# Seven folded k-block pairs instead of six in the down products of two MLPs

**Trace summary.** The page is one execution under the profiler, slowest core; times in us unless marked ns, Lnnn a source line. Parts: engine busy times, 40 slices in busy tenths (PEclk is TensorE's granted clock), DMA queues, the critical chain, the costliest instruction groups (busy, mean ns, idle before and its releaser), DMA issues.

```text
span 1611.4 us, 25720 instructions
## 1 busy us (share of the span) xinstructions
PE 1598.8 (99%) x9277; PEld 1349.0 (84%) x9277; DVE 1285.6 (80%) x1895; ACT 967.8 (60%) x1470; POOL 94.2 (6%) x119
## 2 busy tenths in 40 slices
PE   9999999999999999999999999999999999999998
PEld 7888888887678888888888888888888888778886
DVE  5987898875968889788885767878878788778888
ACT  7743655455866555666555636665576656866654
POOL 1441000011000000100001000000010000100000
PEclk9999999999999999999999999999999999999999
DMA  9322554573125545555466444554655555235553
GB/s 334 136 102 106 200 191 178 215 296 123 61 79 201 191 183 210 193 186 196 172 243 263 177 163 183 183 185 180 235 183 182 192 195 213 105 140 199 183 186 127
DMA packets 41523, 292.84 MB, mean 182 GB/s; under 512 B 4928, under 2 KB 4960, under 8 KB 7008
## 3 DMA queue, kind: packets, MB, share of 16 engines
q1 hardware_dynamic: 40032, 283.05, 48.0%
q0 software_dynamic: 1264, 8.41, 1.5%
q10 hardware_dynamic: 144, 0.26, 0.0%
HBM read 290.65 MB, written 1.05 MB: 181 GB/s over the span
## 4 chain that ended last, share of the span: by engine, by line
PE 95%; DVE 2%; ACT 2%; issue 1%; POOL 0%; POOLq 0%; DVEq 0%; ACTq 0%
PE ps L791 27%; PE ps L797 14%; PE ps L755 11%; PE ps L757 11%; PE ps L766 11%; PE ps L852 3%; PE ps L856 3%; PE ps L853 3%; PE ps L877 1%; PE ps L1295 1%; PE ps L1090 1%; PE ps L1091 1%; PE ps L1099 1%; PE ps L1617 1%; PE ps L1603 1%
## 5 line engine op out<-in xcount | busy, mean ns | idle before, releaser
L2516 DVE TENSOR_TENSOR w_lo<-raw,w_hi 128x1024 fp32r<-128x1024 f32 x460 | 549.6, 1220 | 89.8 <-ACT w_hi L1789 89.2
L1789 ACT ACTIVATE w_hi<-raw 128x1024 fp32r<-128x1024 f32 x459 | 462.3, 1037 | 124.8 <-PE ps L766 105.6
L791 PE MATMUL ps<-h_both,w_hi 128*128 128x512 f32 x1920 | 461.5, 391 | 0.4 <-DVE h_both L2596 0.3
L791 PEld LDWEIGHTS ps<-h_both,w_hi 128*128 128x128 f32 x1920 | 352.1, 188 | 69.8 <-issue 1.7
L797 PEld LDWEIGHTS ps<-h_both,w_lo 128*128 128x128 f32 x1920 | 247.7, 191 | 10.3
L797 PE MATMUL ps<-h_both,w_lo 128*128 128x256 f32 x1920 | 250.9, 283 | 0.0
L1926 ACT ACTIVATE tm<-ps 128x512 f32<-128x512 f32 x120 | 71.7, 598 | 180.5 <-PE ps L797 180.0
L755 PE MATMUL ps<-w_hi,hid_hi 128*128 128x512 f32 x436 | 170.6, 391 | 0.0
L757 PE MATMUL ps<-w_hi,hid_lo 128*128 128x512 f32 x436 | 169.8, 389 | 0.0
L2673 DVE TENSOR_TENSOR tm<-ps,tm 128x512 f32<-128x512 f32 x120 | 82.9, 690 | 93.8 <-ACT tm L1926 93.4
L755 PE MATMUL ps<-w_hi,h_both 128*128 128x512 f32 x368 | 146.5, 398 | 0.2 <-DVE h_both L2596 0.2
(11 more groups left out here) (434 smaller groups left out, 2020.3 us busy)
## 6 DMA issues: line engine op xcount, KB each, us to landing
raw<-in_stream SPq DMA_DIRECT2D x264, 1024.0 KB, 4.8
ns_w<-in_ns_w POOLq DMA_DIRECT2D x1, 4096.0 KB, 17.4
ln_rows<-in_ln_rows POOLq DMA_DIRECT2D x2, 1024.0 KB, 10.4
row_const<-in_const_rest SPq DMA_DIRECT2D x1, 1076.0 KB, 18.6
raw<-in_second_halves SPq DMA_DIRECT2D x2, 512.0 KB, 7.3
x_sb<-in_x SPq DMA_DIRECT2D x1, 1024.0 KB, 9.7
row_const<-in_fin_rows POOLq DMA_DIRECT2D x2, 512.0 KB, 8.1
out<-x_row SPq DMA_DIRECT2D x3, 256.0 KB, 2.5
```

The source lines that it names most:

```text
L791: pe.matmul(bank[c], w_hi[:, slot, cols], h_both[:, :, k, :], start=(k == 0), stop=False)
L1789: act.activation(w_hi[:, static % 2, part], raw[:, r % RING, part], ACT.Copy).then_inc(hi_ready, 1)
L2516: dve.tensor_tensor(w_lo[:, static % 2, part], raw[:, r % RING, part], w_hi[:, static % 2, part].bitcast(F32), ALU.subtract).then_inc(lo_r ...
```

**Starting point.**

| | us |
|---|---|
| median of 3 runs | 1612.65 (1612.58 to 1612.84) |
| the profiled execution, its own time | 1613.18 |
| span of the profiled execution | 1611.4 |
| PE busy | 1598.8 (99%) |
| DVE busy | 1285.6 (80%) |
| ACT busy | 967.8 (60%) |

**Reference program.**

```python
def squared_relu_mlp(h, w_up, w_down):
    return jnp.square(jax.nn.relu(h @ w_up)) @ w_down

x = x + squared_relu_mlp(rms_norm(x, mlp_norm[layer]), w_up[layer], w_down[layer])
```

**Change tried.** Seven pairs of k-blocks (2, 6, ..., 26) are folded in the two MLPs instead of six. 18 k-blocks stay ordinary: five O panels for each half of the columns, the fifth of which now has two k-blocks instead of four (it is loaded as a full panel of 1 MB). The order becomes

`O00 S0 O01 S1 O02 S2 O03 S3 O04 S4 O10 S5 O11 S6 O12 O13 O14`

`mlp_s_hi` and `mlp_s_lo` grow by 2 KB each, so `mlp_s` moves to 96 KB, and `mlp_t` to 64 KB, where `inner` lies. DVE therefore waits on `t_lo` for the last low part of the hidden values, which reads `inner`, before it writes the first sums into `mlp_t`.

```diff
 def seven_pairs(kt):
     if kt == FF // P:
-        return [4 * n + 2 for n in range(6)]
+        return [4 * n + 2 for n in range(7)]
     return [4 * n + 2 for n in range(4)]
...
-        mlp_s_hi = view("mlp_s_hi", [P, 6, 4, P], 68 * KB, F32R)
-        mlp_s_lo = view("mlp_s_lo", [P, 6, 4, P], 80 * KB, F32R)
-        mlp_s = view("mlp_s", [P, 4, P], 92 * KB)
-        mlp_t = view("mlp_t", [P, 2, NB], 94 * KB)
+        mlp_s_hi = view("mlp_s_hi", [P, 7, 4, P], 68 * KB, F32R)
+        mlp_s_lo = view("mlp_s_lo", [P, 7, 4, P], 82 * KB, F32R)
+        mlp_s = view("mlp_s", [P, 4, P], 96 * KB)
+        mlp_t = view("mlp_t", [P, 2, NB], 64 * KB)
...
         def seven(f_count, b):
-            return b > 0 and (b % 2 == 1 and b <= 11 if f_count == 2 else b % 4 == 3 and b <= 15)
+            return b > 0 and (b % 2 == 1 and b <= 13 if f_count == 2 else b % 4 == 3 and b <= 15)
...
                 low_part(up.blocks - 1, up.blocks - 1)
+                if f_count == 2:
+                    dve.wait_ge(t_lo, t0 + up.blocks)
                 split_seven(layer, down, 0, w_sums, ("sums", "more", 2, 3))
```

**Outcome.** New time over old: 1.0014, so close to no change.

The changed kernel takes 1614.97 us, the one before 1612.64 us (medians of 20 runs each). The ratio is 1.0014, with a 95% interval of 1.0008 to 1.0020: slower by 1.3 to 3.2 us. The 0.2% that the prediction names as what can be told from no change is the upper end of that; with 20 runs of each kernel 0.14% can be told too. The profiled execution of the changed kernel took 1614.88 us, its span is 1613.0 us (before 1611.4).

What follows compares the result with a forecast made beforehand. PE, busy 99% of the span, was taken to bound the kernel. The terms gave +0.53 us in mlp0 and +1.56 in mlp1, together +2.1 on the median 1612.65: 1614.7 us, forecast 1613.3 to 1616.2, stated range 1611.8 to 1616.3.

Steps and rivals of the forecast that it cites:

- The unit and the saving: PE in the down products: 0.2267 us for a product of 512 columns, three fewer a layer, 0.68 us saved.
- (a): Last steps of the up product: the seventh set of token sums costs nothing, covered by DVE's 0.68 us of idle time.
- (b): In front of S0's sums: DVE's new wait on t_lo costs 0.11 us a layer, ends 0 and 0.25.
- (c): S4 behind the half panel O4': too little cover for its preparation, 0.35 us lost a layer, ends 0.2 and 0.6.
- (d): PE's transposes in front of O13 wait for fold part 0: 0.75 us in each layer, ends 0.3 and 1.5.
- the restart: Within (d) and (e): PE goes on 0.22 us after the row it waited for ends.
- (e): Low products of O14': covered in mlp0; in mlp1, where DVE writes x_row, 1.03 us of waiting, ends 0 and 2.
- (f): One more 1 MB panel load a layer: costs nothing; if one came late, up to its 4.8 us.
- Everything is hidden: Rival: DVE or ACT get ahead in S5 and S6, fold and O14' not late: 1611.3 us, up to 1612.4; chance 0.12.
- O12's buffer late: Rival: O12 is split only after S6 has ended, each layer losing 2.55 us more: 1619.8 us; chance 0.06.
- The late load: Rival: the extra megabyte comes late once a layer, by a third to all of 4.8 us: 1618 to 1624; chance 0.03.

Runs made afterwards that it cites:

- sums made ahead: The "both repairs" kernel with mlp_t in two buffers, DVE making the next folded panel's first sums one panel ahead: 1618.8 us, ratio 1.0037.
- the last attempt: The "both repairs" kernel with ACT's squares for the loss put ahead of the norm's copies in mlp1: 1613.03 us, ratio 1.0005.
- everything behind the last full panel: The changed kernel with PE's transposes behind O13 in both MLPs, and O14' split before the norm (on DVE also before fold part 1): 1617.78 us, ratio 1.0031.
- both repairs: The "everything behind the last full panel" kernel with mlp_t laid over h_both and no wait on t_lo: 1617.25 us, ratio 1.0027.

**Why the forecast held, point by point.**

The forecast was 1614.7 us, the measured median is 1614.97; the sum was to be +2.1 us (0.53 and 1.56), the stretches show +1.88 (0.46 and 1.42). One row of the kernel before is needed below, PE's first product in ffn00's S3 behind the wait of the earlier trace rows:

```profile
810.78 0.50 PE L852 MATMUL ps<-w_hi,ffn_s_hi 128*128 128x512 f32 x1
```

- **The unit and the saving** (-0.68 a layer). Not to be seen alone, but the terms below with -0.68 give +0.43 and +1.40, the stretches +0.46 and +1.42, so it holds within 0.03.
- **(a), token sums at nothing.** From the last transposes in front of it to O0, which is nearly the whole up product, PE takes 87.19 us in both layers, in this kernel as in the one before, and it has no new wait there. Right.
- **(b), the wait, 0.11.** Measured 0.15 in the changed kernel, 0.11 and 0.15 alone, and gone with the wait. Right in mechanism, 0.04 too small. DVE's sums start 0.60 us after the row in front of them without the wait, 0.72 us with it. The Trainium skill (VectorE: DVE Perf Modes, § The DRAIN you can't avoid) says of a chain of operations that a semaphore costs nothing extra, and that an operation that is not held starts earlier. The trace shows the second case, in which the wait has a price.
- **(c), S4 behind the half panel, 0.35.** Measured 0.32, and it moves with the half panel. The price was right because it was taken from the same form in ffn00; the reason that I gave beside it was wrong. I wrote of DVE's 6.76 us against the cover; the sums made ahead show that it is the chain from the freed buffer through ACT, DVE and ACT again that is too long.
- **(d), the transposes behind the fold, 0.75.** Measured 0.64: 0.59 of wait and 0.05 in the transposes themselves. Part 0 started 1.08 us after O12's first product, as worked out (311.18 - 310.10). The term that was off is the restart. I had set 0.22 us from the earlier trace rows, worked back from the end of S3 by even steps; PE started at 323.77, 0.07 us after the fold's last result by the 0.08 that I allowed. I had read the row wrongly, for by the row above PE goes on at 810.78, 0.06 us after ACT's copy. The other 0.16 us lie in the products behind it, which follow each other more slowly at first (the second starts 0.34 us after the first, not 0.23). With 0.07 for the restart and 0.05 for the slower transposes, (d) comes to 0.65 and (e) to 0.98. The kernel with six pairs and S5 one panel later shows that the distance alone makes this wait.
- **(e), O14' in mlp1 alone, 1.03.** Measured 0.97 (9.25 us against mlp0's 8.28), and in mlp0 no wait, as the two rows of each layer above show. Right.
- **(f), the additional load.** No wait for a load shows up on PE, DVE or ACT in either stretch. Right.
- **The rivals.** "Everything is hidden" falls with the two waits on line 877. "O12's buffer late" falls with the fold's start 1.08 us after S6's last product, where it would have been 3.63 (1.08 + 2.55). The late load falls with (f).

The medians lie 0.45 us further apart than the stretches. The interval of the ratio holds both; what the rest is, if it is anything, stays open. That the median lies only 0.27 us from the forecast is therefore partly luck: the terms together were 0.2 us too large, and the 0.45 us lie on the other side.

What my expectations of the repairs missed, twice, was not in the prediction: I moved work on DVE and PE and did not follow ACT's queue up to the first copies of the next layer.

**What to carry to other kernels.**

Where one engine is busy for 99%, a product saved is worth its time only if whatever follows it is not already due: here 0.68 us of saving a layer met four dates that had been kept with little or nothing to spare, and the price of each could be worked out beforehand from rows of the trace. When a step is moved to mend such a date, follow every queue that it is in up to the next layer's first product: the last attempt gave the time back because ACT's queue had been read to its end, while those before it that moved the loss's rows or the norm lost more at the end of mlp1 than they had gained. Below a tenth of a per cent, measure from one named row to another, not by the span: the part of the kernel before O0 of mlp0 alone differed by 2.0 us between the profiled executions of the eleven kernels (247.91 to 249.93). Put the second row far enough behind the change, since in the last experiment half of the gain was lost just behind the stretch.

**What the runs showed of the hardware.**

Two kernels in which PE stood still for 3.0 us in front of ffn00 lost 1.7 us more behind that wait. The granted clock by microseconds, in the kernel "everything behind the last full panel" (columns: window and its us; busy us and count of PE, PEld, DVE, ACT and POOL; granted clock; DMA share; GB/s):

```profile
651.00:652.00 1.00, 0.13 (x1) 0.16 (x2) 0.20 (x1) 1.00 (x2) 0.10 (x1) 1.00 0.00 0
652.00:653.00 1.00, 1.00 (x3) 0.81 (x4) 1.00 (x2) 1.00 (x2) 0.00 (x0) 0.52 0.00 0
653.00:654.00 1.00, 1.00 (x4) 0.71 (x4) 1.00 (x3) 1.00 (x2) 0.00 (x0) 0.50 0.00 0
...
655.00:656.00 1.00, 1.00 (x8) 0.90 (x7) 1.00 (x2) 0.00 (x0) 0.00 (x0) 0.78 0.00 0
```

PE had stood still until 651.87, with a granted clock of 1.00; once it ran again, from the second of these rows on, it had its lower level, 1.2 GHz instead of 2.4, until within the last of them, and ffn00's first half step took 4.43 us instead of 2.77. In "both repairs" the same came a microsecond later, and the half step took 4.42 us. In "sums made ahead" PE stood still for as long (2.97 us, the weight load 3.36 in all three), and the granted clock stayed at 1.00 and the half step at 2.88 us. A wait of this length can cost more than half its length again, then, and need not; what decides it, these runs don't show. The Trainium skill (TensorE: Matmul & The Clock Gate, § HAM oscillation — how this bites in real kernels) tells of PE falling to its half clock over a wait for a load, so that the work behind it starts slowly. Here the waits were for ACT's copies; two of the three agree.
